# Hybrid DeltaNet and S5 block: modulation product turned round, one DMA order, U on seven banks around it, paired decay columns, y moved within SBUF, z behind y

### Which function is being tuned?

```python
mod = c @ w_ada[layer] + b_ada[layer]
shift, scale, gate = jnp.split(mod, 3, axis=-1)
h = rmsnorm(x) * (1.0 + scale[:, None, :]) + shift[:, None, :]
proj = h @ w_in[layer]
qkv, z_a, beta_in, a_in, u_s5, z_b, gate_a, gate_b = jnp.split(proj, split_idx, axis=-1)
y_a = deltanet_branch(qkv, z_a, beta_in, a_in, ...)      # conv, decay, chunked delta rule, norm, projection
y_b = s5_branch(u_s5, z_b, ...)
#   y = S5 scan of u_s5 + d_skip * u;  gy = gelu(y)
#   y = gy * sigmoid(gy @ glu_w + glu_b);  y_b = (y * silu(z_b)) @ w_proj
merged = jax.nn.sigmoid(gate_a) * y_a + jax.nn.sigmoid(gate_b) * y_b
x = x + gate[:, None, :] * (merged @ w_out[layer])
return rmsnorm(x) * final_norm_w
```

### Which lines change?

1. Modulation: the pieces of w_ada are the left operand and c is one moving column, 16 products with one column for each piece, into one bank; the broadcast copy of c, the pick of the diagonal and the sum behind it go away.
2. All loads of x and w_ada come from one queue in one order, x first, with room for all 8 tiles of x; DVE normalises all 8 tiles before the S5 parameters.
3. U begins after the first half of the modulation, on seven banks (phases 0 to 6) for k = 0 to 3; modulation blocks 2 and 3 come after k = 1 and k = 2 on TensorE, and the last phase of k = 0 to 3 follows. DVE takes `column_block(2)` and `(3)` only once both are done. ScalarE alone copies U out, phase by phase.
4. The decay and beta columns: high and low weights lie side by side, so two products do the work of three.
5. The J product of the state comes after the first block of taps instead of the second.
6. y goes from SBUF to SBUF by DMA (`y4`) instead of the products with `sel`.
7. Three of the four z products stand at the end of the block before, behind y; `hO` is computed there on DVE.

```diff
                     def modulation(f):
-                        if f >= 2:
-                            pe.wait_ge(ada_out, f - 1)
                         for r in range(2):
                             u = 2 * f + r
                             pe.wait_ge(ada_in[u % RA], 16 * (u // RA + 1))
-                            for k in range(KT // 2):
-                                mm = pe.matmul(ps[:, 4 + f % 2, :], cB[:, r * KT // 2 + k, :], wada[:, u % RA, k, :], ...)
+                            for j in range(KT // 2):
+                                for k in range(KT // 2):
+                                    mm = pe.matmul(mod_at(f)[:, j:j + 1], ada_piece[u][:, k, j * P:(j + 1) * P],
+                                                   cT[:, r * KT // 2 + k:r * KT // 2 + k + 1], ...)
                             mm.then_inc(ada_used, 1)
...
-                    for n in range(3):
+                    for n in range(NT):
                         transpose_x(n)
-                    pe.wait_ge(cB_done, 1)
-                    for f in range(3):
-                        modulation(f)
-                        for n in ((3, 4), (5, 6, 7), ())[f]:
-                            transpose_x(n)
-                    modulation(3)
-                    for t in range(TILE_U, TILE_ZB):
-                        wait_lo(pe, t)
-                        for kk in range(2):
-                            ...
-                            for jr in range(STEP):
-                                mm = product3(pe, ps[:, jr, :], ...)
-                        mm.then_inc(w_used, 1)
+                    modulation(0)
+                    modulation(1)
+                    for k in range(KT // 2):
+                        wait_h(k)
+                        for jr in range(STEP - 1):
+                            u_part(k, jr)
+                        if k in (1, 2):
+                            modulation(k + 1)
+                    pe.wait_ge(mod_done, len(ADA))
+                    for k in range(KT // 2):
+                        mm = u_part(k, STEP - 1)
+                        if k % 2:
+                            mm.then_inc(w_used, 1)
+                    for k in range(KT // 2, KT):
+                        wait_h(k)
+                        for jr in range(STEP):
+                            mm = u_part(k, jr)
...
                     def column_block(f):
-                        dve.wait_ge(ada_used, 2 * f + 2)
-                        dve.tensor_tensor(pick[:, :, :], ps[:, 4 + f % 2, :]..., cst[:, IDENT:IDENT + 1, :]..., ALU.mult)
-                        dve.tensor_reduce(modT[:, c0:c0 + 4], pick[:, :, :], AX, ALU.add).then_inc(mod_done, 1)
-                        dve.tensor_tensor(modT[:, c0:c0 + 4], modT[:, c0:c0 + 4], bada[:, c0:c0 + 4], ALU.add)
+                        dve.wait_ge(ada_used, 2 * f + 2 if f < 2 else 2 * len(ADA))
+                        dve.scalar_tensor_tensor(modT[:, c0:c0 + 4], mod_at(f), 1.0 if m == SCALE else 0.0, bada[:, c0:c0 + 4],
+                                                 ALU.add, ALU.add).then_inc(mod_done, 1)
...
-                    for n in range(3):
+                    for n in range(NT):
                         normalise(n)
-                    s5_angle(dve, link, n_par)
+                    s5_angle(dve, link, n_par, small_in)
                     s5_factor(dve, link, n_par, are, aim)
-                    normalise(3)
                     s5_rotations(dve, link)
-                    normalise(4)
-                    column_block(0)
-                    normalise(5)
                     s5_powers(dve, link, n_par, are, aim, pw)
-                    normalise(6)
                     ...
                     table_double(ct, st_, 2)
+                    column_block(0)
                     column_block(1)
-                    one_plus_scale(0, 5)
-                    normalise(7)
-                    table_double(ct, st_, 4)
...
                     h_lo(dve, KT // 2 - 1)
+                    table_double(ct, st_, 4)
                     column_block(2)
-                    table_double(ct, st_, 8)
                     column_block(3)
-                    one_plus_scale(1, 10)
...
+                    table_double(ct, st_, 8)
+                    wait_lo(dve, TILE_U + 2)
                     table_start(ct2, st2)
...
-                    dve.wait_ge(w_used, TILE_ZB)
-                    for jr in range(1, STEP, 2):
-                        dve.tensor_copy(un[:, :, jr, :], ps[:, jr, :]...).then_inc(un_done, 1)
                     for b in range(1, 8, 2):
                         dve.wait_ge(ug_full, b + 1)
...
-                                mm = product3(pe, ps[0:2 * HEADS, 6 + n, :], baH[:, k, :], baL[:, k, :], hH[...], hL[...], k == 0, k == KT - 1)
+                                if k < KT - 1:
+                                    pe.matmul(rows2, baP[:, k, :], hH[:, k, cols_], start=(k == 0), stop=False)
+                                mm = pe.matmul(rows1, baH[:, k, :], hL[:, k, cols_], start=False, stop=False)
...
-                    for i in range(NY):
-                        y_taps(i)
+                    y_taps(0)
+                    ...
                     pe.wait_ge(state, 9)
                     pe.matmul(ps[:, 3, :], cst[:, JSWAP, :], flat(t2), start=True, stop=True).then_inc(J_full, 1)
+                    y_taps(1)
...
-                        if i:
-                            y_rows(i - 1)
...
-                    y_rows(CT - 1)
+                    pe.wait_ge(own_ready, 1)
+                    for n in range(3):
+                        z_rows(pe, n)
...
+                    for i in range(CT):
+                        sp.wait_ge(yo_done, 2 * i + 2)
+                        sp.dma_start(y4[:, i * P:(i + 1) * P],
+                                     yo[i % NY].rearrange("c j g i -> c j (g i)")).then_inc(y_moved[i % NY], 16)
```

More of the change, by code:

```diff
@@ L73 @@
 NTILES = TILE_OUT + KT
-RX, RA = 3, 2
+RX, RA = 4, 4
 RW, RS = 3, 3
@@ L105, in build_program @@
         cst = sb("cst", [P, NCONST, P])
+        raw_at = nc.sbuf_base
         raw = sb("raw", [P, RW, D])
+        hO = sb("hO", [P, KT, OWN])
+        own_ready = sem("own_ready")
+        y_at = nc.sbuf_base
         wH = sb("wH", [P, RS, D], F32R)
+        y4 = nc.alloc_sbuf_tensor_at("y4", [P, S5W], F32, offset=y_at)
         wL = sb("wL", [P, RS, D], F32R)
@@ L172, in product3, with z_rows @@
             return pe.matmul(dst, ll, rh, start=False, stop=last)
+        def z_rows(pe, n):
+            t = TILES_ZB[n]
+            wait_landed(pe, t)
+            for kk in range(2):
+                k = 2 * n + kk
+                mm = pe.matmul(ps[:, 0, :], hO[:, k, :], raw_of(t)[:, kk * CW:(kk + 1) * CW], start=(k == 0), stop=(k == KT - 1))
+            mm.then_inc(w_used, 1)
         gstack = ExitStack()
@@ L223, in link @@
                 pool.wait_ge(bb_done, n[0])
[L224 to L232, removed]
+            if part == 0:
+                link(pool.tensor_tensor(bbst[:, :, :], fi, bi, ALU.mult))
+                link(pool.tensor_tensor(r_, fr, br, ALU.mult))
+                link(pool.tensor_tensor(r_, r_, bbst[:, :, :], ALU.subtract))
+            elif part == 1:
+                link(pool.tensor_tensor(i_, fr, bi, ALU.mult))
+                link(pool.tensor_tensor(bbst[:, :, :], fi, br, ALU.mult))
+                link(pool.tensor_tensor(s5b[:, 1, :, :], i_, bbst[:, :, :], ALU.add))
+            else:
+                link(pool.tensor_copy(s5b[:, 0, :, :], r_))
+                link(pool.tensor_copy(bbst[0:PS, :, :], s5b[0:PS, 0, :, :]))
+                link(pool.tensor_copy(bbst[PS:P, :, :], s5b[PS:P, 1, :, :]))
         def s5_links(dve, n):
@@ L317, in build_program @@
             s1 = sb_in(c1)
-            xr = nc.alloc_sbuf_tensor_at("xr", [P, RX, D], F32, offset=h_at + KT // 2 * T * 4)
+            xr = nc.alloc_sbuf_tensor_at("xr", [P, NT, D], F32, offset=h_at)
+            ada_low, ada_high = (nc.alloc_sbuf_tensor_at(n, [P, 2, KT // 2, CW], F32, offset=h_at + (KT + k) * T * 4) for n, k in (("ada_low", 0), ("ada_high", KT // 2)))
             tables = s1("tables", [P, 3 * D])
             xT = s1("xT", [P, KT, T])
-            wada = s1("wada", [P, RA, KT // 2, CW])
+            wada = s1("wada", [P, 2, KT // 2, CW])
+            ada_piece = [t[:, n, :, :] for t in (ada_low, wada, ada_high, wada) for n in range(2)]
             cT = s1("cT", [P, KT])
@@ L348, in build_program @@
             early = p1[:, :, :, :].rearrange("p g j i -> p (g j i)")
[L349 to L352, removed]
+            tab2 = raw[:, 2, 0:2 * GROUPS * STEP].rearrange("p (a g k) -> p a g k", a=2, g=GROUPS)
             dta = s1("dta", [P, 3, HEADS])
-            baH = s1("baH", [P, KT, 2 * HEADS], F32R)
-            baL = s1("baL", [P, KT, 2 * HEADS], F32R)
+            baP = nc.alloc_sbuf_tensor_at("baP", [P, KT, 4 * HEADS], F32R, offset=raw_at + (2 * D + 2 * GROUPS * STEP) * 4)
```

(138 more changed lines are left out.)

113 lines of the change are left out of this document (42 added, 71 removed).

### Where does the old version spend its time?

How to read it: one execution, slowest core, us unless ns; L and a number is a source line. 1 busy time by engine, 2 the same in 40 slices (tenths; PEclk the granted TensorE clock), 3 DMA queues, 4 the chain that set the end, 5 groups by cost and what they waited for, 6 DMA issues and landing times. The chain is left out here.

```text
span 710.5 us, 9913 instructions; the slowest of 8 cores (699.5 to 710.5 us)
## 1 busy us (share of the span) xinstructions
PE 632.6 (89%) x3482; PEld 476.5 (67%) x3482; DVE 479.6 (68%) x1303; ACT 262.4 (37%) x644; POOL 167.3 (24%) x130
## 2 busy tenths in 40 slices
PE   2849699599898899999999999999999999999974
PEld 2433599586485377877877887878778877575531
DVE  2689899847302225688888878888888788875132
ACT  3535410132031244644355345453563444322110
POOL 1023394473000113402213124032221211101000
PEclk9977688678886899999999999999999999999998
DMA  8846100013205383501203105021030030447573
GB/s 270 260 154 199 43 1 0 1 18 51 89 3 177 104 231 129 147 32 56 93 2 99 51 1 129 21 79 71 1 90 1 7 112 3 154 166 228 197 204 122
DMA packets 22787, 67.41 MB, mean 95 GB/s; under 512 B 7361, under 2 KB 7697, under 8 KB 21714
## 3 DMA queue, kind: packets, MB, share of 16 engines
q1 hardware_dynamic: 21216, 63.05, 29.2%
q10 hardware_dynamic: 1522, 3.72, 1.7%
HBM read 65.03 MB, written 0.56 MB: 92 GB/s over the span
## 5 line engine op out<-in xcount | busy, mean ns | idle before, releaser
L170 PE MATMUL ps<-hH,wH 128*128 128x512 f32 (+1 forms) x320 | 132.0, 412 | 1.6 <-PEq L1015 1.4
L172 PE MATMUL ps<-hH,wL 128*128 128x512 f32 (+1 forms) x320 | 118.5, 370 | 0.0
L171 PE MATMUL ps<-hL,wH 128*128 128x512 f32 (+1 forms) x320 | 118.1, 369 | 0.0
L165 POOL TENSOR_TENSOR wL<-raw,wH 128x1024 fp32r<-128x1024 f32 x27 | 65.5, 2429 | 176.3 <-ACT wH L160 176.3
L170 PEld LDWEIGHTS ps<-hH,wH 128*128 128x128 f32 x320 | 60.8, 190 | 10.9 <-issue 4.9
L172 PEld LDWEIGHTS ps<-hH,wL 128*128 128x128 f32 x320 | 60.3, 189 | 10.8
L1580 ACT ACTIVATE xs<-ps,cols 128x128 f32<-128x128 f32 x56 | 20.6, 367 | 118.1 <-PE ps L1433 118.0
L171 PEld LDWEIGHTS ps<-hL,wH 128*128 128x128 f32 x320 | 60.9, 190 | 4.3
L1758 DVE SCALAR_TENSOR_TENSOR kc<-cin_k,cw,kc 128x1024 f32<-128x1024 f32 x24 | 30.8, 1282 | 13.0 <-ACT kc L1513 12.4
L1706 POOL TENSOR_TENSOR dec<-dec,cst 128x128 f32<-128x128 f32 x8 | 3.6, 455 | 141.4 <-ACT dec L1558 141.4
L638 PE MATMUL ps<-wada,p 128*128 128x512 f32 x64 | 34.1, 691 | 2.2 <-DMA wada<-in_wada_dram 2.1
(11 more groups left out here) (410 smaller groups left out, 1399.0 us busy)
## 6 DMA issues: line engine op xcount, KB each, us to landing
raw<-in_w_dram SPq DMA_DIRECT2D x63, 512.0 KB, 4.6
wada<-in_wada_dram SPq DMA_DIRECT2D x8, 1024.0 KB, 6.6
rg<-g_scratch SPq DMA_DIRECT2D x8, 512.0 KB, 7.2
gtan<-in_wgate_dram SPq DMA_DIRECT2D x8, 512.0 KB, 4.2
xr<-in_x_dram ACTq DMA_DIRECT2D x5, 512.0 KB, 8.5
kc<-in_w_dram SPq DMA_DIRECT2D x4, 512.0 KB, 8.5
xr<-in_x_dram SPq DMA_DIRECT2D x3, 512.0 KB, 6.7
Y<-in_w_dram SPq DMA_DIRECT2D x2, 512.0 KB, 9.5
```

The lines of the kernel that those rows point to most:

```text
L165: ins = eng.tensor_tensor(lo, raw_of(t), hi.bitcast(F32), ALU.subtract)
L170: pe.matmul(dst, lh, rh, start=first, stop=False)
L171: pe.matmul(dst, lh, rl, start=False, stop=False)
L172: return pe.matmul(dst, ll, rh, start=False, stop=last)
```

### How fast was the old version?

| what | value |
| --- | --- |
| median of 3 runs | 715.91 us (714.1 to 715.93) |
| profiled execution: its own time | 712.58 us |
| span of its slowest core (core 4) | 710.5 us, granted clock 0.926 |
| span of the quickest core (core 0) | 699.5 us, granted clock 0.965 |
| PE busy in the whole span | 632.6 us (89%) |
| DVE busy in the whole span | 479.6 us (68%) |
| DVE busy in 80 to 140 us | 54.63 us of 60 |
| PE idle before the transposes of U (L669) | 7.8 us, released by DVE |
| one 128x512 product of U in the middle of that stage | 0.26 us from one to the next, clock 0.81 |

### What happened to the run time?

Change in run time: +1.1%.

The change makes the kernel slower: 722.84 us (median of 8 runs, 720.23 to 734.72) against 716.87 for the kernel before on the same chip, a ratio of 1.0114 with a 95% interval of 1.0059 to 1.017. On another chip it was 722.12 against 706.46 us, a ratio of 1.0215 (1.0185 to 1.0244).

The account below looks back on a forecast made before the run. The prediction took DVE's fixed order, not PE, to bound the front: 10 us late, 7 gained, 2 lost, about 5 late; the back gains 10, so 715.9 - 5 = 711.0 us, between 700.0 and 721.0.

Parts of the forecast that it names:

- What bounds the front: Up to the first weights' transposes: DVE's fixed order binds, not PE; PE starts them at 146.92 us.
- The term that failed: Front: DVE, waiting for both late modulation blocks, has them at 90 us, 10 us late.
- The loads of weights: Late modulation blocks on PE: weight loads set their length, 7 us each against 8.66 before.
- The copies of U on ScalarE: Front: copying U on ScalarE leaves DVE only four copies, about 2.8 us, and gains some 7 us.
- The table doubling moved behind the late blocks: Front, on DVE: one table doubling moved behind the late modulation costs 2 us more.
- the front's sum: Up to the first weights' transposes: 10 us late, 7 gained, 2 lost; about 5 us late.
- The rival: POOL's tables fall on DVE's after later modulation; front loses 11 us, back gains 7, 720 us; chance of slower 0.27.
- The back: Decay columns to DeltaNet stage: 10 us gained, 4.5 up to y's states and 5.5 from there.
- The carry to the end: DeltaNet stage onward: PE's and unchanged, so the difference, 5 us late and 10 gained, carries to the end.

Follow-up runs that it names:

- The later parts of the change alone: Kernel before plus two products for three in decay columns, J ahead of second taps, y moved within SBUF, three z products behind y: 696.07 us, ratio 0.9825.

### Why was the prediction wrong?

The prediction was 711.0 us, 5 us faster than before, in a range of 700 to 721. The kernel took 722.84 us and is slower, by a ratio of 1.0114 on one chip and 1.0215 on another. Its mechanism was right: a later modulation against copies taken off VectorE and a shorter back. One term of the sum was mis-sized by 18 us, and a smaller one by 2.

**What bounds the front: right.** It said that VectorE's fixed order sets the first weights' transposes, not TensorE. The changed kernel has TensorE idle for 19.4 us before them, released by VectorE. Where only TensorE's order was altered, so that U began 22 us later but modulation was through 18 us sooner, the kernel took 703.98 us, 0.9935 of the kernel before.

**The term that failed: when VectorE gets the two late modulation blocks.** The prediction put that at 90 us: first product of U at 58, 18 us of products, two blocks of 7 us. Measured were 108.0 us. First, U began at 67.4 us: the two early blocks of one-column products took 13.7 us each at a granted clock of 0.50 and ended at 62.6 us, and VectorE's own work ahead of them ended at 62.2 (both on core 4), so that neither would have allowed 58. Then the two late blocks took 11.0 and 9.2 us and not 7. Last, the 63 products of U took 20.3 us and not 18, as behind each block TensorE went on at its lower level (1.2 GHz): a dozen products at 0.43 us from one to the next before it came back to 0.24, some 2 us each time. The loads of weights were named as what sets a one-column block, and the rows agree: in a window of 27.00 us over the two early blocks the weight loads are busy for all of it. But 7 us a block is 109 ns for each of its 64 records, and the quickest of the four blocks took 144 ns (core 4).

**The main cause of the measured outcome is this wait.** VectorE stands idle for 26.1 us ahead of the late blocks, while 64 us of its work, on which the S5 branch hangs, lie behind them: its span from the last block to the first weights was 67.1 us before and 64.1 after. So 26.9 us of delay at the block became 24.2 us at the first weights, of which the back returned 7.7 us, counted against the cores of before without a lowered clock. Most of it is the place of the blocks: moved ahead of U in the changed kernel, with nothing else altered, the delay at the block fell to 8.8 us and that at the first weights to 7.0. On one chip the kernel with the blocks ahead of U and in their old form took 702.5 us where the change took 722.12. The one-column form is not the cause by itself: put alone into the kernel before it gave a ratio of 1.0033 (0.9998 to 1.0068), as VectorE's 7.7 us of waiting for it were partly paid by the picking and summing that it saves. How much of the 26.9 us the old form would have saved at the changed places was not tried.

**What is left of the delay.** With the blocks ahead of U in the one-column form, VectorE was at the third one at 82.0 us and waited 7.9 us for TensorE. With the old form and the blocks through at 66.6 us it never waited, but still took the last one at 88.4 against 81.1 us before: all eight tiles of x are normalised first, the whole chain of S5 parameters follows them, and four blocks are picked and summed, 6.1 us. What the eight normalisations cost it was only read from the traces, not tried alone.

**The copies of U on ScalarE: right.** Expected were 7 us less by them. From VectorE's first copy to the first weights' transposes it was 9.6 us before and is 2.6 now, the 2.46 us of the four copies that stay.

**The table doubling moved behind the late blocks: 4.2 us and not 2.** From the last block to VectorE's first copy it was 57.3 us before and is 61.5 now. Ahead of the last block five of the doubling's six products of 128x256 took 0.41 to 0.43 us; behind it each takes 2.2 to 2.6 us beside GpSimd's work (both on core 4). So the front's sum of 10 late, 7 gained and 2 lost, 5 in all, was measured as 26.9, 7.0 and 4.2, 24.1 in all.

**The rival: the right danger, half its size.** It had VectorE's tables fall on GpSimd's after a still later block and the front losing 11 us; it lost 24. That its total of 720 us comes near 722.84 is chance, as half of the cores of the kernel before show a lowered clock in its profile there; on the chip where they don't, the loss was 15.7 us and not 4. Filling VectorE's wait with its tables gave back 9.2 us at the first weights and not the 16 expected, as a product of 128x256 that takes 2.56 us beside GpSimd's work takes 0.42 alone. This agrees with what the Trainium skill says in "SBUF — State Buffer", section "SBUF: two separate sides": GpSimd and an operation of VectorE with two inputs in SBUF take turns at a shared pair of ports, and whoever starts first keeps it for the whole instruction. A GpSimd product of 128x1024 lasts 2.0 to 2.5 us here, and that is the length to which the small VectorE products are stretched.

**The back: right in kind, a little smaller.** Expected were 10 us. The later parts of the change alone gave 9.1 us between the first weights and the DeltaNet stage at an equal clock (90.1 to 81.0 us) and a ratio of 0.9825 for the whole kernel; the whole change gave 7.7 us against the cores of before without a lowered clock. Of the 9.1 us, 5.7 lie ahead of y's first states (expected 4.5) and 3.4 behind them (expected 5.5): the end of the block waits for z, the loads of glu's weights begin only behind it (a wait of 3.18 us), and glu runs at the lower clock, 6.30 us for what took 3.60. The row of 250.18 us from which the back was counted is that of a core of before with a lowered clock; those without it started the DeltaNet stage at 238.0 to 240.2 us.

**The carry to the end: right.** From the DeltaNet stage on the kernels take 461.5 and 461.7 us, as medians of the cores' own differences.

### What carries over to other kernels?

Filling an idle TensorE early is worth nothing when the engine behind it is the bound; ask of every product that is put in front of another who waits for that other one, and what stands behind the wait in that engine's order. A product that feeds a short but early step of the busiest in-order engine belongs ahead of bulk work, even if the bulk then starts 20 us later. And the length of a stretch of VectorE beside a busy GpSimd is no price for it: here one lasted 29.6 us, its operations take 10.7 us alone, and moving them away gave 9.2.

### What did the runs show of the hardware?

TensorE was busy without a gap through the one-column products and still held at its lower level. The windows of the changed kernel (core 4; PE, PEld, DVE, ACT, POOL busy, granted clock, DMA share, GB/s) have 0.50 beside a full 27 us at the two early blocks, 0.67 at the third, which began at the full clock, and 0.50 behind it:
```profile
35.00:62.00 27.00, 27.00 (x129) 27.00 (x128) 21.43 (x81) 7.85 (x30) 5.79 (x4) 0.50 0.39 129
...
80.00:90.00 10.00, 10.00 (x61) 9.96 (x60) 2.03 (x6) 0.00 (x0) 1.36 (x3) 0.67 0.00 0
90.00:97.00 7.00, 7.00 (x21) 5.91 (x21) 0.00 (x0) 0.00 (x0) 0.00 (x0) 0.50 0.00 0
```
With all four blocks ahead of U in the one-column form, the last two have the same (core 7 of that run):
```profile
63.00:90.00 27.00, 27.00 (x128) 27.00 (x128) 18.04 (x21) 9.23 (x9) 7.59 (x7) 0.50 0.31 101
```
With the old form at the same places, 512 moving columns against a broadcast c, the second to fourth blocks took 7.03 us each, and their window (core 3 of that run) has a granted clock of 1.00:
```profile
45.80:67.00 21.20, 20.80 (x49) 8.93 (x47) 19.06 (x61) 0.09 (x1) 5.80 (x4) 1.00 0.57 177
```
So products of one column cost 213 ns each record at the lower level (13.65 us over 64), kept TensorE at 1.2 GHz, and took the clock down for the products of U behind them, 90 to 97 us. "TensorE: Matmul & The Clock Gate" of the Trainium skill, section "What's actually happening", has the clock set by how busy TensorE has been; here 27 us without a gap in the records did not raise it, so busy in the records and busy for the clock were not the same.
